# The experts of a mixture layer in plain fp32, with four 32-column tiles of TensorE side by side

## The edit

Each expert has 96 slots, as three token tiles of 32. The stationary operand of a matmul is one token tile, 32 columns, and four matmuls write the four groups of 32 PSUM partitions: in the first form two token tiles by two halves of the chunk, in the second the third token tile by four quarters. The operands are the fp32 weights as they arrive; there are no halves and no split. Chunks are 512 wide (five, and one of 256), gate, up and down weights lie in rings of three buffers. The normed rows are stored to DRAM, an indirect DMA gathers the rows of each expert, and two indirect DMAs write its output rows to a buffer in DRAM, which is read back at the end and added into x with the gates. More than 96 tokens in an expert lead to further passes over all experts, three in all where one has more than 96.

```diff
--- before.py
+++ after.py
...
-CAP = 128
+CAP = 96
+TILE = 32
+PASSES = -(-S // CAP)
 UNIT = 4096
 DOWN = 2048
-NBODY = 2 * NF
-TURNS = NE // 2
-GU_SLOTS = (0, 1, 2) * 6 + (0, 1, 0, 2)
 GU_PARTS, D_PARTS = 4, 2
+WIDTHS = (512,) * 5 + (256,)
+STARTS = tuple(512 * j for j in range(6))
+NJ = len(WIDTHS)
+RING = 3
+G_SLOT, D_SLOT = 2 * KC * 512, 4 * D
+SKIP = 4096
...
+        g_ring = [place(f"gate_up_{i}", at_, G_SLOT) for i, at_ in enumerate((RAW, SPLIT, RAW + G_SLOT))]
+        d_ring = [place(f"down_{i}", RINGS + D_SLOT * i, D_SLOT).rearrange("p (m n) -> p m n", m=4) for i in range(RING)]
+        def gate_up_view(j):
+            return g_ring[j % RING][:, 0:2 * KC * WIDTHS[j]].rearrange("p (a c n) -> p a c n", a=2, c=KC)
...
+        xn = nc.dram_tensor("normed_rows", (S, D), F32).ap()
+        ybuf = nc.dram_tensor("expert_rows", (2 * S, D), F32).ap()
...
+        def overflow(eng, experts):
             eng.wait_ge(sem("overflow_known"), 1)
             most = eng.value_load(over[0:1, 0:1], min_val=0, max_val=S)
             with eng.If(most > CAP):
-                second_pass()
+                for k in range(1, PASSES):
+                    experts(k)
...
+            def load_gate_up(e, n, j, first=None):
+                if first:
+                    filled(sp, first)
                 else:
-                    filled(sp, last[s_])
-                expert_gate_up(t_ * 2 + j // NF, j)
-            def load_down(n, t_, j, first=False):
-                if not first or j >= 2:
-                    sp.wait_ge(sem("down_split"), (chunk_no(n, j - 2) + 1) * D_PARTS)
-                elif j == 0:
-                    filled(sp, last[3])
-                expert_down(t_ * 2 + j // NF, j)
+                    sp.wait_ge(sem("gate_up_full_b"), n * NJ + (j - 2))
+                j %= NJ
+                view = gate_up_view(j)
+                for i, wt in enumerate(("w_moe_gate", "w_moe_up")):
+                    src = a[wt][0, bass.ds(e, 1), :, STARTS[j]:STARTS[j] + WIDTHS[j]].rearrange("a (p c) n -> (a p) c n", c=KC)
+                    sp.dma_start(view[:, i], src).then_inc(sem(f"g{j % RING}_loaded"), 16)
+            def load_down(e, n, j, first=None):
+                if first:
+                    filled(sp, first)
+                else:
+                    sp.wait_ge(sem("down_done"), n * NJ + (j - 2))
+                j %= NJ
+                tiles = WIDTHS[j] // P
+                src = a["w_moe_down"][0, bass.ds(e, 1), STARTS[j]:STARTS[j] + WIDTHS[j], :].rearrange("a (m p) n -> (a p) m n", p=P)
+                sp.dma_start(d_ring[j % RING][:, 0:tiles, :], src).then_inc(sem(f"d{j % RING}_loaded"), 16)
...
+                act.dma_start(xn[P * b:P * (b + 1), :], xs[:, b, :]).then_inc(sem("rows_kept"), 16)
...
+            def silu(part, n, j):
+                chunks(act, f"gate_up_full_{'ab'[part]}", n, j)
+                o, src, half = hidden(part, j)
+                nc.scalar.activation(e_sg[part][o, 0:half], src[o, 0:half], ACT.Silu).then_inc(sem(f"silu_{'ab'[part]}"), 1)
...
+            def outputs(n, final):
+                chunks(act, "down_done", n, NJ - 1)
+                if final:
+                    act.wait_ge(sem("rows_written"), 32 * n)
+                for i, width in enumerate((512, 256)):
+                    nc.scalar.activation(e_y[i], psum[Y_BANK + i][:, 0:width], ACT.Copy).then_inc(sem("y_ready"), 1)
...
+            def gather(n):
+                pool.wait_ge(sem("rows_found"), n + 1)
+                if n > 0:
+                    pool.wait_ge(sem("x_turned"), n)
+                else:
+                    pool.wait_ge(sem("rows_kept"), 32)
+                if n > 1:
+                    pool.wait_ge(sem("rows_written"), 32 * (n - 1))
+                e = n % NE
+                nc.gpsimd.indirect_dma_start(e_rows[0:CAP, :], None, xn, bass.IndirectOffsetOnAxis(index_at[0][0:CAP, e:e + 1], 0),
+                                             bounds_check=S - 1, oob_is_err=False).then_inc(sem("rows_gathered"), 16)
+            def scatter(n):
+                pool.wait_ge(sem("places_found"), n + 1)
+                e = n % NE
+                for i, parts in enumerate((2, 4)):
+                    pool.wait_ge(sem("y_ready"), 2 * n + i + 1)
+                    nc.gpsimd.indirect_dma_start(ybuf.rearrange("r (h n) -> (r h) n", h=parts),
+                                                 bass.IndirectOffsetOnAxis(index_at[1 + i][:, e:e + 1], 0), e_y[i], None,
+                                                 bounds_check=2 * S * parts - 1, oob_is_err=False).then_inc(sem("rows_written"), 16)
...
-                        split_low(raw_down[:, j % 2, :], down_hi, down_lo, D_PARTS, "down", chunk_no(n, j) * D_PARTS)
...
+            def product(part, n, j):
+                chunks(dve, f"silu_{'ab'[part]}", n, j)
+                o, src, half = hidden(part, j)
+                nc.vector.tensor_tensor(e_h[part][o, 0:half], e_sg[part][o, 0:half], src[o, half:2 * half],
+                                        ALU.mult).then_inc(sem(f"h_{'ab'[part]}"), 1)
...
+            for b in range(TB):
+                for i in range(2):
+                    dve.wait_ge(sem(f"y{b}{i}_loaded"), 16)
+                    nc.vector.scalar_tensor_tensor(x[:, b, :], y_parts[b][i], y_gate[i][:, b:b + 1], x[:, b, :], ALU.mult,
+                                                   ALU.add).then_inc(sem("x_final"), 1)
+                    dve.wait_ge(sem("x_final"), 2 * b + i + 1)
+            dve.wait_ge(sem("final_gain_loaded"), 16)
...
-                    last = three(psum[count[0]][0:CAP, :].rearrange("p (a n) -> p a n", a=2),
-                                 [t_[:, c, :] for t_ in e_xT[j // NF % 2]], [t_[:, c] for t_ in gate_up[j % 2]], c == 0, c == KC - 1)
...
+            def own(tile, t):
+                return tile[TILE * t:TILE * t + TILE]
+            def gate_up_first(n, j):
+                width, half, wt = WIDTHS[j], WIDTHS[j] // 2, gate_up_view(j)
+                gate_up_arrived(pe, n, j)
+                dst = psum[A_BANK + j % 2][:, 0:width].rearrange("p (a n) -> p a n", a=2)
+                for c in range(KC):
+                    for q in range(4):
+                        t, hh = divmod(q, 2)
+                        last = mm(own(dst, q), e_xT[:, c, TILE * t:TILE * t + TILE], wt[:, :, c, half * hh:half * hh + half],
+                                  start=(c == 0), stop=(c == KC - 1))
+                last.then_inc(sem("gate_up_full_a"), 1)
+            def gate_up_second(n, j):
+                wt = gate_up_view(j)
+                dst = psum[B_BANK][:, 0:2 * P].rearrange("p (a n) -> p a n", a=2)
+                for c in range(KC):
+                    for q in range(WIDTHS[j] // P):
+                        last = mm(own(dst, q), e_xT[:, c, 2 * TILE:CAP], wt[:, :, c, P * q:P * q + P],
+                                  start=(c == 0), stop=(c == KC - 1))
+                last.then_inc(sem("gate_up_full_b"), 1)
+            def turn_hidden(n, j):
+                blocks = WIDTHS[j] // 256
+                chunks(pe, "h_a", n, j)
+                chunks(pe, "h_b", n, j)
+                for jj in range(blocks):
+                    nc.tensor.transpose(psum[T_BANK][:, P * jj:P * jj + P], e_h[0][:, P * jj:P * jj + P], ident)
+                o = slice(0, 64 * blocks)
+                nc.tensor.transpose(psum[T_BANK][:, P * blocks:P * blocks + 64 * blocks], e_h[1][o, :],
+                                    ident[o, o]).then_inc(sem("turned"), 1)
+            def down(n, j):
+                blocks, wt = WIDTHS[j] // 256, d_ring[j % RING]
+                chunks(pe, "hT_ready", n, j)
+                down_arrived(pe, n, j)
+                for m_ in range(2 * blocks):
+                    hh, jj = divmod(m_, blocks)
+                    ends = {"start": j == 0 and m_ == 0, "stop": j == NJ - 1 and m_ == 2 * blocks - 1}
+                    for q in range(4):
+                        t, half = divmod(q, 2)
+                        lo = P * jj + TILE * (2 * t + hh)
+                        mm(own(psum[Y_BANK], q), e_hT[:, lo:lo + TILE], wt[:, m_, 512 * half:512 * half + 512], **ends)
+                    for q in range(4):
+                        lo = P * blocks + TILE * m_
+                        last = mm(own(psum[Y_BANK + 1][:, 0:256], q), e_hT[:, lo:lo + TILE], wt[:, m_, 256 * q:256 * q + 256], **ends)
+                last.then_inc(sem("down_done"), 1)
...
+            def turn_tokens(n, wait=True):
+                pe.wait_ge(sem("rows_gathered"), n * 16 + 16)
+                pe.wait_ge(sem("rows_found"), n + 1)
+                if wait:
+                    pe.wait_ge(sem("places_found"), n + 1)
+                for c in range(KC):
+                    src = e_rows[0:CAP, :].rearrange("t (p c) -> t c p", c=KC)[:, c, :]
+                    last = nc.tensor.transpose(psum[X_BANK + c // 4][:, CAP * (c % 4):CAP * (c % 4 + 1)], src, ident[0:CAP, 0:CAP])
```

(166 more changed lines are left out.)

406 lines of the change are left out of this document (87 added, 319 removed).

## The program it belongs to

```python
def swiglu(h, w_gate, w_up, w_down):
    return (jax.nn.silu(h @ w_gate) * (h @ w_up)) @ w_down

def moe_swiglu(h, w_router, w_gate, w_up, w_down):
    logits = (h @ w_router).astype(jnp.float32)
    top_val, top_idx = lax.top_k(logits, TOP_K)
    top_w = jax.nn.softmax(top_val, axis=-1)
    gates = jnp.sum(jax.nn.one_hot(top_idx, N_EXPERTS, dtype=jnp.float32) * top_w[..., None],
                    axis=-2).astype(h.dtype)
    y = jnp.zeros_like(h)
    for e in range(N_EXPERTS):
        y = y + gates[..., e:e + 1] * swiglu(h, w_gate[e], w_up[e], w_down[e])
    return y
```

## Where the time went without the edit

| what | before |
|---|---|
| median of 3 executions | 1488.02 us (1487.62 to 1509.28) |
| span of the profiled execution | 1486.6 us |
| TensorE matmul busy | 1411.3 us (95%) |
| TensorE weight loads busy | 1120.6 us (75%) |
| VectorE busy | 935.6 us (63%) |
| ScalarE busy | 765.7 us (52%) |
| DMA | 351.74 MB, mean 237 GB/s |
| main queue's packets | 69.3% of the 16 DMA engines' span |
| mean granted TensorE clock | 0.954 of full speed |

### One profiled run, no edit

The page is one execution under the profiler, slowest core; times in us unless marked ns, Lnnn a source line. Parts: engine busy times, 40 slices in busy tenths (PEclk is TensorE's granted clock), DMA queues, the critical chain, the costliest instruction groups (busy, mean ns, idle before and its releaser), DMA issues.

```text
span 1486.6 us, 17129 instructions
## 1 busy us (share of the span) xinstructions
PE 1411.3 (95%) x6102; PEld 1120.6 (75%) x6102; DVE 935.6 (63%) x1145; ACT 765.7 (52%) x1078; POOL 15.9 (1%) x22
## 2 busy tenths in 40 slices
PE   6999889999889998999999999999999999999995
PEld 4877658888777766788787787787787787787783
DVE  2244434454220443787978877977878978868884
ACT  2112323444221441666766666766766757757772
POOL 1000000000010000000000000000000000000000
PEclk9999889999979996999999999999999999999997
DMA  7441274552405513798997998998998988989981
GB/s 274 142 142 62 81 233 154 196 183 77 176 6 165 169 60 111 251 336 272 351 318 268 332 336 282 349 303 281 332 323 296 350 293 289 365 296 304 351 293 64
DMA packets 240806, 351.74 MB, mean 237 GB/s; under 512 B 5273, under 2 KB 222529, under 8 KB 227777
## 3 DMA queue, kind: packets, MB, share of 16 engines
q1 hardware_dynamic: 240032, 347.81, 69.3%
q10 hardware_dynamic: 464, 2.09, 0.4%
q0 software_dynamic: 208, 0.55, 0.1%
HBM read 349.36 MB, written 1.05 MB: 236 GB/s over the span
## 4 chain that ended last, share of the span: by engine, by line
PE 84%; DVE 7%; issue 4%; ACT 3%; DMA 1%; POOL 0%; DVEq 0%; ACTq 0%; POOLq 0%
PE bank L1648 19%; PE bank L1650 18%; PE bank L1649 18%; PE bank L1480 17%; PE bank L1790 4%; DVE gu_lo L1160 3%; ACT gu_hi L634 1%; PE bank L1836 1%; PE bank L1800 1%; PE bank L1464 1%; PE bank L1536 1%; DMA x<-in_x 1%; DVE down_lo L1160 1%; ACT down_hi L634 1%; PE bank L1543 1%
## 5 line engine op out<-in xcount | busy, mean ns | idle before, releaser
L1160 DVE TENSOR_TENSOR gu_lo<-raw,gu_hi 128x1024 fp32r<-128x1024 f32 x396 | 461.6, 1218 | 18.5 <-ACT gu_hi L634 16.4
L634 ACT ACTIVATE gu_hi<-raw 128x1024 fp32r<-128x1024 f32 x396 | 387.4, 1053 | 0.0
L1160 DVE TENSOR_TENSOR down_lo<-raw,down_hi 128x1024 fp32r<-128x1024 f32 x198 | 233.7, 1222 | 144.5 <-ACT down_hi L634 144.2
L634 ACT ACTIVATE down_hi<-raw 128x1024 fp32r<-128x1024 f32 x198 | 198.9, 1052 | 233.3 <-PE bank L1650 233.3
L1648 PE MATMUL bank<-gu_hi,expert_xT_hi 128*128 128x512 f32 x704 | 299.0, 425 | 11.7 <-issue 5.3
L1649 PE MATMUL bank<-gu_lo,expert_xT_hi 128*128 128x512 f32 x704 | 286.3, 407 | 0.0
L1650 PE MATMUL bank<-gu_hi,expert_xT_lo 128*128 128x512 f32 x704 | 286.0, 406 | 0.0
L1648 PEld LDWEIGHTS bank<-gu_hi,expert_xT_hi 128*128 128x128 f32 x704 | 137.9, 196 | 50.4 <-DVE gu_lo L1160 16.6
L1650 PEld LDWEIGHTS bank<-gu_hi,expert_xT_lo 128*128 128x128 f32 x704 | 137.3, 195 | 33.8
L1649 PEld LDWEIGHTS bank<-gu_lo,expert_xT_hi 128*128 128x128 f32 x704 | 137.7, 196 | 26.3
L1648 PE MATMUL bank<-down_hi,expert_hT_hi 128*128 128x512 f32 x352 | 140.3, 399 | 3.7 <-DVE expert_hT_lo L1398 3.7
(11 more groups left out here) (225 smaller groups left out, 1485.0 us busy)
## 6 DMA issues: line engine op xcount, KB each, us to landing
raw<-in_w_moe_gate SPq DMA_DIRECT2D x88, 1024.0 KB, 8.4
raw<-in_w_moe_up SPq DMA_DIRECT2D x88, 1024.0 KB, 10.8
raw<-in_w_moe_down SPq DMA_DIRECT2D x88, 1024.0 KB, 5.5
raw<-in_w_ff_gate SPq DMA_DIRECT2D x11, 1024.0 KB, 5.5
raw<-in_w_ff_up SPq DMA_DIRECT2D x11, 1024.0 KB, 8.0
raw<-in_w_ff_down SPq DMA_DIRECT2D x11, 1024.0 KB, 9.6
raw<-in_w_in_a SPq DMA_DIRECT2D x6, 1536.0 KB, 7.1
raw<-in_w_out SPq DMA_DIRECT2D x4, 2048.0 KB, 9.6
```

The lines of the kernel that those rows point to most:

```text
L634: nc.scalar.activation(dst[:, n * i:n * i + n], src[:, n * i:n * i + n], ACT.Copy).then_inc(sem(done), 1)
L1160: nc.vector.tensor_tensor(lo_[:, at_], src[:, at_], hi_[:, at_].bitcast(F32), ALU.subtract).then_inc(sem(f"{what}_split"), 1)
```

## Forecast, written ahead of the run

The prediction took DMA, at 99 us an expert, to bound the changed kernel: 1488 - 89 (experts) + 18 (outside them) = 1417 us. It predicted 1420 us, range 1365 to 1550 us.

## Timing with the edit

Change in run time: -4.9%.

| what | before | after |
|---|---|---|
| median | 1487.82 us (4 executions) | 1409.59 us (1405.83 to 1426.70, 4 executions) |
| after / before | | 0.9505, 95% interval 0.9445 to 0.9566 |
| span of the profiled execution | 1486.6 us | 1404.0 us |
| one expert, turn to turn | 110.1 us | 100.3 us |
| first product of the experts to the end of their last | 591.6 to 1470.2 us | 591.1 to 1379.9 us |

The kernel is 5% faster.

A forecast was written before the change was run, and what follows sets the result against it.

The forecast's parts named there:

- DMA sets the end: In the experts, loading weights takes 99 us each against TensorE's 94 us, so 8 x (110.1 - 99) = 89 us less.
- the new products: TensorE's plain fp32 products: 51,712 columns an expert at 1.73 ns with four tiles side by side, 89.6 us at full overlap.
- the whole of TensorE's work: TensorE in one expert: products of 89.6 us plus about 4 us for 18 + 8 transposes, 94 us.
- wider rows: Gate and up loads: rows of 2 KB and 4 KB instead of 1 KB raise 332 GB/s to an estimated 350 GB/s.
- Its 99 us: Time of one expert's 34.6 MB of weights at the estimated 350 GB/s; at 332 GB/s it would be 104 us.
- is only their waits: Halves taken off VectorE and ScalarE: these engines are not the limit, so only their waits are gained; no size given.
- 18 us outside the experts: Added time: 6 us reading 2 MB of output rows back, and store, first gather and last scatter at 4 us each.
- 89 us was forecast: Saving over the eight experts, 8 x (110.1 - 99) us.
- The strongest way to the other side: TensorE's tiles reach only 75% overlap: 123 us an expert, kernel about 1610 us; slower by over 2% had 0.28.

## Afterwards

### Why the prediction was right in its number and wrong in what sets it

The kernel took 1409.6 us where 1420 us was forecast, 0.9505 of before (0.9445 to 0.9566). The direction and the size were right; the main step, "DMA sets the end", was wrong, and that the size came out was luck.

**The main cause.** TensorE sets the time of the experts before and after. With its waits and stops it took 110.1 us for an expert before. Its work for one is now 93.4 us, and the turn of its loop adds 6.9 us: 100.3 us. The largest gain is the gather of tokens, most of which left TensorE: 9.7 us an expert fell to 2.3 us. The products gave another 4.5 us. By pieces, before and after:

| in one expert | before | after |
|---|---|---|
| products | 396 matmuls x 0.234 = 92.7 us | 94.4% of 93.4 = 88.2 us |
| gathering of tokens, with the low clock behind it | 7.4 + 2.3 = 9.7 us | 2.5% of 93.4 = 2.3 us |
| adding rows to x | 1.7% of 110.1 = 1.9 us | 0 |
| transposes of the hidden values | 2.4% of 110.1 = 2.6 us | 3.1% of 93.4 = 2.9 us |
| waits for the splits | about 1.4 us | 0 |
| loop turn, with the low clock behind it | 2 x (2.6 + 1.7) / 6 = 1.4 us | 6.9 us |
| sum, and what was measured | 109.7 and 110.1 us | 100.3 and 100.3 us |

The left column is for six experts in a row, in which the loop turned twice. Tests carry the gather, the waits and the turn on the right. In the kernel before, leaving out 24 of the 32 gather matmuls took the period from 110.9 to 102.4 us. Shrinking the splits took it from 110.1 to 107.4 us and the time down by 25 us, 1.7%; about 1.3 of these 2.7 us came by the clock, which then fell behind 5 of 14 gathers and not behind 11. Both together brought that kernel to 1400.5 us. The products and the rows added to x are read from the traces and were not tested apart.

**Where the products gained.** The three fp32r matmuls of 512 columns start 0.234 us apart at the full clock, as ten intervals in a row show, (1049.65 - 1047.31) / 10 (start, length, what, in the kernel before):

```profile
1047.31 0.39 PE L1650 MATMUL bank<-gu_hi,expert_xT_lo 128*128 128x512 f32 x1
...
1049.65 0.40 PE L1648 MATMUL bank<-down_hi,expert_hT_hi 128*128 128x512 f32 x1
...
1465.38 0.63 PE L1649 MATMUL bank<-down_lo,expert_hT_hi 128*128 128x512 f32 x1
...
1469.65 0.58 PE L1650 MATMUL bank<-down_hi,expert_hT_lo 128*128 128x512 f32 x1
```

From 1465.38 to 1469.65 us, where the granted clock was 0.50, the same matmuls start 0.427 us apart, which is one column a cycle at the lower level of 1.2 GHz; at 2.4 GHz this would be 0.213 us, an estimate, so at the full clock they take 10% more than their columns. The prediction put the new products at 89.6 us and the whole of TensorE's work at 94 us, from the spacing of plain fp32 matmuls and full overlap of the four tiles. The unrolled kernel shows 88.2 and 93.4 us. This step held.

**The step that failed.** The prediction took the 332 GB/s that the kernel before moved for all that its DMA engines could give, let wider rows lift it to 350 GB/s, 99 us an expert, and so "DMA sets the end". The 332 GB/s, at a share of 0.99, were the highest of the 100 us stretches there; over six experts the mean was 315 GB/s at 0.94. Three runs refute the step. With a sixth of the bytes left out, the changed kernel stayed at 1405 to 1407 us while the rate fell to 296 GB/s. With gate and up rows of 1 KB instead of 2 KB it moved 352 GB/s, against 353 GB/s before the edit, and took 1410 to 1412 us. With TensorE's loop unrolled it moved 380 GB/s and took 1366.3 us. With 1 KB rows the share rose with the rate, from 0.94 at 315 GB/s to 1.02 at 345 and 1.04 at 352, so the kernel before had room for 37 GB/s more at least. Row width did count for the share, 0.97 against 1.04 at the same rate, but not for the time. That the kernel before moved no more because TensorE asked for no more follows from the 345 GB/s and 100.7 us an expert that it reached with less work for TensorE, VectorE and ScalarE.

**What the prediction didn't have.** Its 99 us came out near the measured 100.3 us because another cost filled the gap: TensorE's instructions for the first seven experts are a loop, which turns once in each expert. Each turn stops it for 4.6 us and leaves it at half clock for some 3.5 us. Unrolling that loop alone, with the same matmuls and transfers, took 39.2 us off the span, from 1404.0 to 1364.8 us. The kernel before has the stop as well, 2.6 us twice, once in two experts, so it could have been read there; it is only 5.3 us of its 660.8 us for six experts, a small part of the 6.5% marked "issue" on its chain. The Trainium skill, "Runtime: NRT & Kernel Launch", section Instruction fetch mechanics, names such a cost: "A taken branch whose target isn't in the current 2-page window forces a DMA fetch of the target page before execution can continue". The trace agrees with a stop at the turn and with its absence in straight code. That the fetch makes up all of the 4.6 us was not measured apart. The six stops came to 26.6 us with part of the down weights left out, at a DMA share of 0.83, to 27.6 us in the changed kernel at 0.97, and to 29.8 us with 1 KB rows at 1.04; that fits a fetch through busy DMA engines, and doesn't prove it.

**The waits of VectorE and ScalarE.** The prediction said that taking the halves off them "is only their waits". That was right in kind and near in size: 1198 us of busy time went away, and shrinking the splits of the kernel before was worth 2.7 us of each expert, 25 us in all. About half of it were waits; the other half came by the granted clock, which the prediction didn't have.

**The end.** The prediction added 18 us outside the experts, for the first gather and the reading back of the rows. The first product starts at 591.1 us against 591.6 us, so the gather by DMA cost nothing more than the matmuls and copies in its place; behind the last product 7.7 us were added. The 18 us were 11 us too many, and the stretch of the experts lost 89.8 us where 89 us was forecast, for the wrong reason.

**The strongest way to the other side** was that four small tiles reach only 75% of full overlap. They reached it almost fully: 64 matmuls, eight groups of four products with 512 columns, took 6.87 us.

### What to carry to other kernels

When TensorE and DMA are both near full, don't take the DMA rate of the moment as its limit: remove bytes, or remove matmuls, and see which of them the time follows. Price the small matmuls by what they do to the clock as well as by their own time: here 7.4 us of gather had 2.3 us behind it on average. If a long loop body of TensorE turns once per expert, look for an "issue" stop at its turn, and unroll it; here that gave 43 us, where the whole change gave 78 us.

### What the runs showed that I had not expected

- A loop turn of TensorE stopped it for 2.6 us with some 930 matmuls in the body and for 4.6 us with some 1130, and the granted clock behind it was 0.54 for 3.0 to 3.5 us. With the loop unrolled neither appeared, and the clock stayed at 1.00.
- The clock fell to 0.60 without any idle time: 16 gather matmuls of 128 columns took 3.7 us, with weight loads of 0.335 us each running all the while, and the products behind them started 0.43 us apart instead of 0.234 us. It did so behind 11 of 14 gathers, and behind 5 of 14 once VectorE and ScalarE had most of their splits taken away.
- Rows of 1 KB and of 2 KB in the gate and up loads brought the same 352 and 353 GB/s, at DMA shares of 1.04 and 0.97.
- Four fp32 tiles of 32 columns ran at 0.859 us for four products of 512 columns. Three fp32r matmuls on the whole array started 0.427 us apart at the lower clock and 0.234 us apart, not 0.213, at the full one.
- The chain of waits laid 8.7% of the experts' time on VectorE and ScalarE; taking most of their work away gave 2.5%.
